# First mixer: the level exponents of all seven levels on VectorE, the chunk factors behind the third level

## The diff under test

In the first mixer VectorE makes the exponents of all seven levels, and its chunk factors come behind the third level and not behind the last. GpSimd makes only the weights' low parts there. ScalarE's exponentials and VectorE's products of the levels go from 0 to 6 in order (before: 3, 4, 0, 1, 5, 6, 2). The second mixer is as it was.

```diff
-    POOL_LEVELS = 3
+    POOL_LEVELS = 3 if mx.gla else 0
...
-    ORDER = [0, 1, 2, 3, 4, 5, 6] if mx.gla else [3, 4, 0, 1, 5, 6, 2]
...
             def head(h, final):
-                pool.wait_ge(b_ready, h + 1)
+                if POOL_LEVELS:
+                    pool.wait_ge(b_ready, h + 1)
                 for l in range(POOL_LEVELS):
                     exponents(pool.tensor_tensor, l)
                     pool.drain().then_inc(pool_diff, 1)
...
-                for l in ORDER[n0:n1]:
+                for l in range(n0, n1):
                     if l < POOL_LEVELS:
                         act.wait_ge(pool_diff, h * POOL_LEVELS + (l + 1))
...
-                def level_exponents():
-                    for l in range(POOL_LEVELS, NL):
+                def level_exponents(l0, l1):
+                    for l in range(l0, l1):
                         exponents(nc.vector.tensor_tensor, l)
                         dve.drain().then_inc(dve_diff, 1)
...
-                        l, m = ORDER[n], LEVELS[ORDER[n]]
+                        l, m = n, LEVELS[n]
...
                     dve.drain().then_inc(v_ready, 1)
-                    level_exponents()
+                    level_exponents(POOL_LEVELS, NL)
                 else:
                     nc.vector.tensor_add(kd[:, :], k2[:, 0, :], k2[:, 1, :])
                     dve.wait_ge(q_sig_done, h + 1)
                     nc.vector.tensor_mul(q[:, :], zc[:, 0, :], zc[:, 1, :])
-                    level_exponents()
+                    level_exponents(0, 3)
                     chunk_factors()
+                    level_exponents(3, NL)
```

## The program it belongs to

```python
def step(S, inp):
    qi, ki, vi, gi = inp
    bcum = jnp.cumsum(gi, axis=2)
    b_last = bcum[:, :, -1:, :]
    o_inter = jnp.einsum('bhtd,bhde->bhte', qi * jnp.exp(bcum), S)
    diff = bcum[:, :, :, None, :] - bcum[:, :, None, :, :]
    decay = jnp.where(causal, jnp.exp(jnp.minimum(diff, 0.0)), 0.0)
    att = jnp.einsum('bhtd,bhtsd,bhsd->bhts', qi, decay, ki)
    o = o_inter + jnp.einsum('bhts,bhse->bhte', att, vi)
    S = jnp.exp(b_last[:, :, 0, :])[..., None] * S + jnp.einsum(
        'bhsd,bhse->bhde', ki * jnp.exp(b_last - bcum), vi)
    return S, o
```

## Where the time went without the edit

| | |
|---|---|
| median of three runs | 4535.59 us (4531.42 to 4538.36) |
| the profiled execution | 4540.88 us, span 4539.1 us |
| PE busy, of the span | 4110.9 us, 91% |
| VectorE (DVE) busy | 3770.3 us, 83% |
| ScalarE (ACT) busy | 1645.4 us, 36% |
| GpSimd (POOL) busy | 1995.1 us, 44% |
| from 226 to 665 us (seven of the first mixer's heads): PE, DVE, ACT, POOL busy | 397.73, 363.55, 211.43, 162.15 of 439.00 us |

### Profiler output for the unedited kernel

How to read it: one execution, slowest core, us unless ns; L and a number is a source line. 1 busy time by engine, 2 the same in 40 slices (tenths; PEclk the granted TensorE clock), 3 DMA queues, 4 the chain that set the end, 5 groups by cost and what they waited for, 6 DMA issues and landing times. The chain is left out here.

```text
span 4539.1 us, 72999 instructions
## 1 busy us (share of the span) xinstructions
PE 4110.9 (91%) x24791; PEld 3707.8 (82%) x24791; DVE 3770.3 (83%) x6714; ACT 1645.4 (36%) x2312; POOL 1995.1 (44%) x1435
## 2 busy tenths in 40 slices
PE   7889987868899999999996878895999999999997
PEld 3588887866799999999985877884789999999996
DVE  7688885699788888999996786488978888999997
ACT  7544542213333333333334442321433333333333
POOL 3133432215544545566653221320745445565653
PEclk9999997988999999999997998797999999999998
DMA  9411112204999999999982110320899999999995
GB/s 366 160 47 57 47 42 81 62 27 111 310 361 362 363 360 359 365 363 359 363 317 68 54 41 20 99 62 6 202 356 361 363 361 362 359 362 362 360 363 205
DMA packets 616028, 1049.50 MB, mean 231 GB/s; under 512 B 229699, under 2 KB 388870, under 8 KB 615430
## 3 DMA queue, kind: packets, MB, share of 16 engines
q1 hardware_dynamic: 467814, 508.86, 33.1%
q0 software_dynamic: 147456, 536.94, 31.8%
q10 hardware_dynamic: 672, 2.62, 0.1%
HBM read 982.75 MB, written 65.54 MB: 231 GB/s over the span
## 5 line engine op out<-in xcount | busy, mean ns | idle before, releaser
L1922 POOL DMA_INDIRECT rows_ex<-in_peer_v,ctx_index x512 | 708.0, 1383 | 476.4 <-DVE row_acc_ex L1997 360.8
L1922 POOL DMA_INDIRECT rows_ex<-in_peer_u,ctx_index x512 | 586.6, 1146 | 628.9 <-DVE dots_ex L2000 501.8
L2083 PE MATMUL pu_ex<-h_hi,uT_hi_ex 128*128 128x384 f32 x2048 | 715.2, 349 | 1.9 <-ACT coef_ex L1947 1.0
L1997 DVE SCALAR_TENSOR_TENSOR row_acc_ex<-rows_ex,factor_ex,row_acc_ex 128x1024 f32<-128x1024 f32 x512 | 657.8, 1285 | 52.8 <-issue 11.2
L2083 PE MATMUL pu_ex<-h_lo,uT_hi_ex 128*128 128x384 f32 x2048 | 692.5, 338 | 0.0
L2083 PE MATMUL pu_ex<-h_hi,uT_lo_ex 128*128 128x384 f32 x2048 | 692.3, 338 | 0.0
L2091 PE MATMUL py_ex<-v_hi_ex,c_hi_ex 128*128 128x512 f32 x1536 | 622.6, 405 | 0.0
L2000 DVE CUSTOM_DVE_ANT_0 rows_ex<-rows_ex,h_row_ex 128x1024 f32<-128x1024 f32 x512 | 604.6, 1218 | 0.0
L2091 PE MATMUL py_ex<-v_lo_ex,c_hi_ex 128*128 128x512 f32 x1536 | 601.3, 391 | 0.0
L2091 PE MATMUL py_ex<-v_hi_ex,c_lo_ex 128*128 128x512 f32 x1536 | 601.0, 391 | 0.0
L1988 DVE TENSOR_TENSOR uT_lo_ex<-pT_ex,uT_hi_ex 128x512 fp32r<-128x512 f32 x512 | 352.0, 688 | 176.5 <-ACT uT_hi_ex L1936 168.0
(11 more groups left out here) (434 smaller groups left out, 8504.6 us busy)
## 6 DMA issues: line engine op xcount, KB each, us to landing
u_raw_ex<-in_peer_u SPq DMA_DIRECT2D x256, 512.0 KB, 6.8
v_raw_ex<-in_peer_v SPq DMA_DIRECT2D x256, 512.0 KB, 6.2
ada<-in_ada_w SPq DMA_DIRECT2D x24, 2048.0 KB, 9.1
gates<-stage_ro SPq DMA_DIRECT2D x12, 4096.0 KB, 16.0
g_raw_ex<-gates SPq DMA_DIRECT2D x256, 192.0 KB, 6.2
w_raw_hgrn<-in_hgrn_w_in SPq DMA_DIRECT2D x40, 512.0 KB, 4.1
w_raw_re<-in_peer_w_q SPq DMA_DIRECT2D x32, 512.0 KB, 3.7
w_raw_gla<-in_gla_w_in SPq DMA_DIRECT2D x25, 512.0 KB, 4.0
```

Of the source, the lines that this page charges most:

```text
L1922: pool.indirect_dma_start(out=rows[m % RING][:, :], out_offset=None, in_=a["peer_u" if m < TG * NC else "peer_v"].rearrange("l n d -> (l n ...
L1997: nc.vector.scalar_tensor_tensor(row_acc[g][:, :], rows[j][:, :], factor[:, j:j + 1], row_acc[g][:, :], ALU.mult, ALU.add).then_inc(row_fr ...
L2083: last_ = nc.tensor.matmul(pu[:, 0:TD], w[:, k, :], x[:, k, 0:TD], start=(k == 0 and w is uT_hi[b] and x is h_hi), stop=(k == DC - 1 and w ...
```

## A guess before measuring

VectorE's work from scan to last level product was taken to bound each first-mixer head. Subtractions (5.8 us) against ended interference (5.9), and 1.7 us less waiting against one 2.2 us stall, gave no change: 4535 us, 4513 to 4555.

## Timing with the edit

Change in run time: +0.76%.

The changed kernel takes 4569.88 us (median of four runs, 4569.66 to 4576.19) against 4535.85 us (median of four runs of the kernel before): a ratio of 1.0076, 95% interval 1.0064 to 1.0088, slower by 34 us. The profiled execution took 4576.19 us, its span is 4574.4 us.

The account below looks back on a forecast made before the run.

Parts of the forecast that it names:

- The exchange of the subtractions: First mixer, each head: VectorE's twelve added subtractions, at most 5.8 us, against 5.9 us back from GpSimd's ended interference; nearly even.
- The gain from an earlier TensorE: First mixer: TensorE's work moves up about 4 us, ending VectorE's wait for key-value sums, 1.7 us a head, 14 us in all.
- The number of stalls: Next head's two low parts fall upon the last level products; one stall of 2.2 us takes back the 1.7 us.
- strongest way to slower: Both low parts stall a product: 4.4 less 1.7 us a head, +22 us, 4557 us; anything slower had chance 0.28.
- the prediction's best case: Neither of the next head's two low parts stalls a last level product in the first mixer: 4522 us.

## Afterwards

### Why the prediction was wrong

**The main cause.** The change lets TensorE run ahead. So the next head's two low parts (of the weights, a GpSimd subtraction each), which GpSimd makes when TensorE has done with the weights' buffers, move from behind VectorE's last level products onto them. They stall VectorE twice a head, and TensorE, which waits for those products, then runs its scores at half clock (0.50 granted, 1.2 GHz). With the low parts held until the last level product the changed kernel took 4539.88 instead of 4569.88 us; with TensorE kept busy in the wait by products that nothing uses it took 4552.83 us; with both edits 4524.17 us. So the two edits took off 45.7 us. Of these 34 are the loss, and 12 a gain that the loss had covered, and that showed only with TensorE kept busy as well.

In what follows the first part of a head runs from VectorE's chunk differences to the end of its last level product, and the second part from there to the next head's chunk differences.

**The exchange of the subtractions was right.** The prediction held VectorE's twelve added subtractions (at most 5.8 us) to be paid by the end of GpSimd's interference (5.9 us). In the kernel with both edits VectorE was busy 37.86 us in the first part, with all twelve; before it was 38.51 us.

**The gain from an earlier TensorE was right in size, in part by luck.** The prediction took 1.7 us a head from VectorE's wait for the key-value sums, and nothing from VectorE's work. With both edits, so without the stalls, the first part measured 40.78 us against 42.63: 1.85 us less. Of these 1.20 us are waiting and 0.65 us work.

**The number of stalls failed.** The prediction said that the low parts, some four microseconds earlier, would fall upon the last level products, and then let one stall of 2.2 us take back the 1.7 us. There were two: 3.04 less 0.89 and 2.96 less 0.82 us, 2.15 and 2.14. Less the 1.85 us they make the 2.44 us by which the first part grew. The low parts come as a pair, back to back in 5.24 us, and each stalled VectorE once. They began 5.2 us earlier and not four, 2.43 us before the unstalled first part would have ended (40.78 less 38.35), with five operations left. Four microseconds is what TensorE's 27.5 us of waiting for low parts come to over seven heads; but 12.0 of them stood in the first head, the others had 2.6 us each, and the wait for the chunk factors, 8.2 us in all, of which all but 1.2 went too, was not counted. What else makes up the 5.2 us is not traced. The prediction named both stalls as its strongest way to slower, at 4557 us, and gave everything slower a chance of 0.28. Its 22 us for them counted eight heads; the last head makes no low parts for a next one, and seven heads give 18.9 us.

**The clock was left out.** No term of the prediction stood for what TensorE would do after an idle time. In the kernel before TensorE waited 0.86 us for the last level product; in the changed kernel it waited 8.50 us, was granted 0.50 of its clock over the first chunk's scores and into the second's, and the second part grew from 20.84 to 23.18 us. Seven heads of 2.34 us are 16.4 us; keeping TensorE busy took off 17.1 us. With the 2.44 us of the first part, seven usual heads lose 33.5 us, and the kernel lost 34 (the seven steps as profiled lost 29.7, since one head of the kernel before took 1.7 us longer and the first of the changed kernel 1.8 us less). The same gap is in the prediction's best case, 4522 us if no product is stalled: with the low parts held none was, but the scores still ran at half clock, the second part took 22.27 us, and the kernel 4539.88 us. The Trainium skill, in "TensorE: Matmul & The Clock Gate", section "What's actually happening", has two levels of this clock, chosen by how busy the engine has lately been. The trace agrees: 0.50 over the first scores and 1.00 over the later ones, with one window of 0.55 between.

**What the early chunk factors are for.** A kernel with all seven levels on VectorE but the chunk factors behind the seventh took 4565.91 us. The low parts stood in the right place there, but TensorE waited 6.81 us for the chunk factors and fell to half clock at that point. So the levels' move alone gains nothing here, and each order pays where TensorE runs into a VectorE that is behind it. An expectation that this kernel would be like the one before was wrong, since it reckoned VectorE's work and forgot that TensorE would come to the chunk factors earlier and wait.

### What to carry to other kernels

When a change lets one engine run ahead, list what its progress triggers on the others, and look where each of those lands: here two background operations moved by a few microseconds from a wait onto the path. Hold such operations behind the semaphore that ends the path. And give a lengthened TensorE wait a price beyond its own length, since the work behind it may run at half clock.

### What the runs showed of the hardware

After 4.22 us without work, in the kernel with the low parts held, TensorE's scores ran at 1.2 GHz (granted clock 0.50): eight 128-wide products took 2.08 us instead of 1.16. After waits of about 1 us (0.86 in the kernel before, 1.09 us in the kernel with both edits) they took 1.16 us. The wait of 8.50 us in the changed kernel slowed two chunks' scores, that of 4.22 us one in the head shown. A wait of 2.14 us went either way: in the kernel before, TensorE's ten transposes behind it took 1.31 us in one head (at 498.59) and 2.40 us in another (at 433.45, granted clock 0.51). That other head took 65.15 us, where a usual one took 63.47.

In these traces a low part, whose inputs are in SBUF, held up a VectorE product with two inputs in SBUF for 2.14 and 2.15 us, where one low part takes 2.34 us (half of 4.68) by itself. It did not hold up the masking, which reads PSUM. In the kernel with both edits the pair of low parts runs beside a masking of the scores, whose first input is in PSUM: GpSimd's timeline and then VectorE's,

```profile
508.33 4.68 POOL L682 TENSOR_TENSOR w_lo_hgrn<-w_raw_hgrn,w_hi_hgrn 128x1024 fp32r<-128x1024 f32 x2 [17.20 <-DVEq L1050]
```

```profile
510.21 0.96 DVE L1055 TENSOR_TENSOR am_hgrn<-pA_hgrn,level_mask 128x768 f32<-128x768 f32 x1 [2.08 <-PE pA_hgrn L1156]
```

The masking took the 0.96 us that it takes elsewhere, and the low parts 4.68 us where they took 5.24 beside the level products: the stall cost both sides. The Trainium skill, in "SBUF — State Buffer", section "Who interferes with whom", has this: a VectorE instruction with two SBUF inputs contends with a GpSimd instruction that reads SBUF, and the port pair that they share is an exclusive lock. The rows agree: 2.15 and 2.14 us lost to two low parts.
